# The RMS norm of the second mixer moved into the closing pass of the first layer's experts

### What is the reference?

```python
def rmsnorm(x, g):
    x32 = x.astype(jnp.float32)
    y = x32 * lax.rsqrt(jnp.mean(x32 * x32, axis=-1, keepdims=True) + EPS)
    return (y * g.astype(jnp.float32)).astype(x.dtype)

def modulate(h, shift, scale):
    return h * (1.0 + scale[:, None, :]) + shift[:, None, :]

# layer 0: x = x + gate * mixer(modulate(rmsnorm(x, norm_mix_g[0]), shift, scale))
#          x = x + gate * moe(modulate(rmsnorm(x, norm_ffn_g[0]), shift, scale))    -> x2
# layer 1: h = modulate(rmsnorm(x2, norm_mix_g[1]), shift, scale)                   <- this norm
#          x = x2 + gate * ssd_mixer(h, ...)      # h @ ssm_w_in comes first
#          then its experts
```

### What does the change do?

In the first layer `phase_experts` gets the four ring slots of the next weights as `ahead`, and its closing pass then does the norm, a tile at a time. `acc` is squared by ScalarE from on-chip memory as soon as a tile is summed (its squares go to the PSUM banks that the fold of that tile has left), VectorE normalises into `xn`, TensorE turns tile t-1 after the fold of tile t, and both engines evict tile t-1 after the sum of tile t. SyncE loads the modulation before the parts, and the four blocks of `ssm_w_in` after the last part. `phase_norm` for the second mixer and one `recycle` are gone; the second layer's experts run as before (`ahead` is empty).

```diff
...
         late = slots[:, W % 5, :]
         scale, shift = g.scale[:, 1, :], g.shift[:, 1, :]
+        next_scale, next_shift = g.scale[:, 0, :], g.shift[:, 0, :]
+        next_gain, next_more = sb("next_gain", [P, KD]), sb("next_more", [P, KD])
+        next_ss, next_ms, next_rstd = sb("next_ss", [P, NT]), sb("next_ms", [P, NT]), sb("next_rstd", [P, NT])
+        xn = g.work[:, 2:2 + NT, :]
         ident = const(g, "ident")
         parts = g.dram["parts"]
         fold_bank = lambda t, half: bank(g, 2 * t + half)
@@ -1500,6 +1506,11 @@
                 sp.wait_ge(s.down, 2 * last_user[W - 5] + 2)
                 sp.dma_start(late.rearrange("p (j n) -> p j n", j=KD),
                              g.dram["sh_w3"][layer].rearrange("(p j) n -> p j n", j=KD)).then_inc(f.sw3, 16)
+                if ahead:
+                    mod = lambda k: g.dram["mod"][1, k * D:(k + 1) * D]
+                    for dst, src in ((next_shift, mod(0)), (next_more[:, :], mod(1)), (next_gain[:, :], g.dram["norm_mix_g"][1])):
+                        sp.dma_start(dst, src.rearrange("(p j) -> p j", j=KD)).then_inc(a.mod, 16)
+                    sp.dma_start(g.gate_b[:, 0, :], mod(2).partition_broadcast(P)).then_inc(a.gate, 16)
                 sp.wait_ge(s.all_added, 1)
                 for c in range(2 * NT):
                     if c >= 3:
@@ -1510,6 +1521,10 @@
                         t = (c - 4) // 2
                         sp.wait_ge(s.summed, 2 * t + 2)
                         sp.dma_start(out_dram[t * P:(t + 1) * P, :], acc[:, t, :]).then_inc(s.store, 16)
+                for n, it in enumerate(ahead):
+                    load_half_block(g, sp, g.dram["ssm_w_in"], n, it)
+                if ahead:
+                    sp.wait_ge(a.gate, 16)
                 for t in range(NT - 2, NT):
                     sp.wait_ge(s.summed, 2 * t + 2)
                     sp.dma_start(out_dram[t * P:(t + 1) * P, :], acc[:, t, :]).then_inc(s.store, 16)
@@ -1791,9 +1806,20 @@
                     if n in (LOOP_AT - 1, NU - 1):
                         hidden_turn(n)
                         down(n)
+                def turn_next(t):
+                    pe.wait_ge(a.xn, t + 1)
+                    for j in range(KD):
+                        tr = pe.transpose(fold_bank(t, j // 4)[:, (j % 4) * P:(j % 4 + 1) * P], xn[:, t, j:D:KD], ident)
+                        if j % 4 == 3:
+                            tr.then_inc(a.tr, 1)
+
                 shared_up(3)
                 for t in range(NT):
                     fold(t)
+                    if ahead and t >= 1:
+                        turn_next(t - 1)
+                if ahead:
+                    turn_next(NT - 1)
 
             @block.scalar
             def _(act):
@@ -1860,6 +1886,24 @@
                     for k in range(2):
                         act.activation(diag[:, 2 * t + k, :], ident, ACT.Identity,
                                        scale=row_gate[:, TOPK - 2 + k, t:t + 1]).then_inc(s.diag, 1)
+
+                def evict_next(t):
+                    act.wait_ge(a.tr, 2 * t + 2)
+                    for j in range(4, KD):
+                        act.activation(hT[:, j, t * P:(t + 1) * P], fold_bank(t, 1)[:, (j - 4) * P:(j - 3) * P],
+                                       ACT.Identity, scale=next_scale[:, j:j + 1], bias=next_shift[:, j:j + 1]).then_inc(a.ev_a, 1)
+
+                if ahead:
+                    act.wait_ge(a.scaled, 1)
+                    for t in range(NT):
+                        act.wait_ge(s.summed, 2 * t + 2)
+                        act.activation(g.ps[:, 2 * t * BANK:2 * (t + 1) * BANK], acc[:, t, :], ACT.Square,
+                                       accum_out=next_ss[:, t:t + 1]).then_inc(a.sq, 1)
+                        if t >= 1:
+                            evict_next(t - 1)
+                        act.wait_ge(a.ms, t + 1)
+                        act.activation(next_rstd[:, t:t + 1], next_ms[:, t:t + 1], ACT.Sqrt).then_inc(a.rstd, 1)
+                    evict_next(NT - 1)
 
             @block.vector
             def _(dve):
@@ -2138,6 +2182,25 @@
                         hidden_turned(n)
                         weigh(n)
 
+                def evict_next(t):
+                    dve.wait_ge(a.tr, 2 * t + 1)
+                    for j in range(4):
+                        dve.tensor_scalar(hT[:, j, t * P:(t + 1) * P], fold_bank(t, 0)[:, j * P:(j + 1) * P],
+                                          next_scale[:, j:j + 1], next_shift[:, j:j + 1], ALU.mult, ALU.add).then_inc(a.ev_v, 1)
+
+                def normalise_next(t):
+                    at = next_ms[:, t:t + 1]
+                    follow = Chain(dve, a.chain, t)
+                    dve.wait_ge(a.sq, t + 1)
+                    follow(dve.tensor_scalar(at, next_ss[:, t:t + 1], 1.0 / D, EPS, ALU.mult, ALU.add))
+                    dve.reciprocal(at, at).then_inc(a.ms, 1)
+                    dve.wait_ge(a.rstd, t + 1)
+                    dve.tensor_scalar(xn[:, t, :], acc[:, t, :], next_rstd[:, t:t + 1], None, ALU.mult).then_inc(a.xn, 1)
+
+                if ahead:
+                    dve.wait_ge(a.mod, 48)
+                    dve.scalar_tensor_tensor(next_scale, next_more[:, :], 1.0, next_gain[:, :], ALU.add, ALU.mult).then_inc(a.scaled, 1)
+                    dve.wait_ge(a.scaled, 1)
                 dve.wait_ge(s.x, 16)
                 dve.wait_ge(s.gates, 1)
                 for t in range(NT):
@@ -2156,6 +2219,12 @@
                             last = dve.tensor_tensor(acc[:, t, :], acc[:, t, :], g.ps[:, 2 * t * BANK:2 * (t + 1) * BANK], ALU.add)
                         last.then_inc(s.summed, 1)
                         dve.wait_ge(s.summed, c + 1)
+                    if ahead:
+                        if t >= 1:
+                            evict_next(t - 1)
+                        normalise_next(t)
+                if ahead:
+                    evict_next(NT - 1)
 
@@ -2569,12 +2638,11 @@
     return f
 
 
-def ffn(g, tag, layer, f, x_dram, out_dram):
+def ffn(g, tag, layer, f, x_dram, out_dram, ahead=()):
 
     with g.nc.sbuf_tensor(f"w13_{tag}", [P, 4, 2 * SLOT], F32) as w13:
         f.w13 = w13
-        phase_experts(g, tag, layer, f, x_dram, out_dram)
-        recycle(g)
+        phase_experts(g, tag, layer, f, x_dram, out_dram, ahead)
 
 
 def even_layer(g):
@@ -2616,7 +2684,7 @@
     return f
 
 
-def ssd_layer(g):
+def ssd_layer(g, early):
     nc = g.nc
     with ExitStack() as mixer:
         mb = lambda n, sh, dt=F32: mixer.enter_context(nc.sbuf_tensor(n, sh, dt))
@@ -2629,8 +2697,6 @@
         with ExitStack() as scan:
             cb = lambda n, sh: scan.enter_context(nc.sbuf_tensor(n, sh, F32))
             d.x, d.BT, d.CT = cb("xs", [P, NT, DIN]), cb("BT", [P, SG, T]), cb("CT", [P, SG, T])
-            early = [g.ring.take(None) for _ in range(4)]
-            phase_norm(g, "mix1", 1, g.dram["x2"], 0, early)
             phase_ssd_in(g, d, early)
             recycle(g)
             g.ring.n = 0
@@ -2663,9 +2729,12 @@
         g.work = sb("work", [P, 6, D])
         phase_ada_head(g)
         f = even_layer(g)
-        ffn(g, "ffn0", 0, f, g.dram["x1"], g.dram["x2"])
-        f = ssd_layer(g)
+        g.ring.n = 1
+        early = [g.ring.take(None) for _ in range(4)]
+        ffn(g, "ffn0", 0, f, g.dram["x1"], g.dram["x2"], early)
+        f = ssd_layer(g, early)
         ffn(g, "ffn1", 1, f, g.dram["x3"], g.dram["out"])
+        recycle(g)
```

More of the change, by code:

```diff
@@ L1391, in load_first, with phase_experts @@
     load_up(f, g, eng, layer, 3, 3)
-def phase_experts(g, tag, layer, f, x_dram, out_dram):
+def phase_experts(g, tag, layer, f, x_dram, out_dram, ahead):
     nc = g.nc
@@ L1404, in phase_experts @@
              "hidden", "hturn", "hturned", "down", "weighted", "added", "done", "wfree", "passed", "chain")
+    if ahead:
+        a = sems(g, "norm_mix1", "mod", "gate", "scaled", "sq", "ms", "rstd", "xn", "tr", "ev_a", "ev_v", "chain")
     w13_full, w2_full = f.w13_full, f.w2_full
```

### Where does the old version spend its time?

One profiled execution on the slowest core, in us unless ns is written; L12 is line 12 of the kernel. 1 busy time (PEld: TensorE's weight loads), 2 busy tenths in 40 slices (PEclk: granted clock), 3 DMA queues, 4 the chain that ended last, 5 costly groups with the idle time before them and its releaser, 6 DMA issues. The chain is left out here.

```text
span 2542.4 us, 25207 instructions
## 1 busy us (share of the span) xinstructions
PE 2320.6 (91%) x8408; PEld 1128.7 (44%) x8409; DVE 1054.9 (41%) x2197; ACT 547.3 (22%) x1518; POOL 373.3 (15%) x395
## 2 busy tenths in 40 slices
PE   6999789999999899974999998959999999989996
PEld 1433555444444344422444446844544444434432
DVE  1799873633333222343003224961363333322225
ACT  2113371111111111102012216930111111111110
POOL 0350460011111111100000001300011111111110
PEclk8999899999999999987999998979999999999998
DMA  6966203899999799976222202012389989989977
GB/s 230 349 234 230 74 24 128 328 355 391 351 393 382 321 414 413 393 275 242 73 76 71 79 2 83 2 67 96 144 339 393 374 336 403 388 328 418 410 315 318
DMA packets 159936, 651.01 MB, mean 256 GB/s; under 512 B 27018, under 2 KB 28202, under 8 KB 123454
## 3 DMA queue, kind: packets, MB, share of 16 engines
q1 hardware_dynamic: 98080, 456.40, 45.9%
q10 hardware_dynamic: 32640, 125.84, 12.6%
q0 software_dynamic: 29088, 67.16, 6.7%
HBM read 623.04 MB, written 65.06 MB: 271 GB/s over the span
## 5 line engine op out<-in xcount | busy, mean ns | idle before, releaser
L1693 PE MATMUL ps<-w_ffn,work 128*128 128x512 f32 (+1 forms) x2080 | 703.1, 605 | 25.6 <-issue 17.2
L1693 PEld LDWEIGHTS ps<-w_ffn,work 128*128 128x128 f32 (+1 forms) x2080 | 272.4, 166 | 388.3 <-issue 388.2
L1719 PE MATMUL ps<-ring,moe_ffn_hidT 128*128 128x512 f32 (+1 forms) x1040 | 357.3, 601 | 4.1 <-DVE moe_ffn_hidT L2012 2.2
L2006 DVE TENSOR_TENSOR moe_ffn_hid<-moe_ffn_hid,ps 128x256 f32<-128x256 f32 x98 | 41.3, 421 | 601.2 <-ACT moe_ffn_hid L1819 601.1
L1819 ACT ACTIVATE moe_ffn_hid<-ps 128x256 f32<-128x256 f32 x98 | 37.7, 384 | 938.8 <-PE ps L1693 938.8
L1542 POOL DMA_INDIRECT parts_scratch<-work,moe_ffn_index_out x98 | 99.1, 1012 | 943.8 <-DVE work L2022 923.1
L2231 PE MATMUL ps<-hT,ring 128*128 128x512 f32 x512 | 222.5, 592 | 0.0
L2022 DVE TENSOR_TENSOR work<-ps,gate_b 128x512 f32<-128x512 f32 x196 | 135.3, 691 | 168.0 <-PE ps L1719 168.0
L1719 PEld LDWEIGHTS ps<-ring,moe_ffn_hidT 128*128 128x128 f32 (+1 forms) x1040 | 130.2, 165 | 161.6 <-issue 158.3
L2302 DVE SCALAR_TENSOR_TENSOR work<-ps,work 128x511 f32<-128x511 f32 (+2 forms) x96 | 71.9, 749 | 269.5 <-ACT work L2268 267.3
L591 PE MATMUL ps<-ring,hT 128*128 128x512 f32 (+1 forms) x384 | 168.5, 591 | 2.4 <-PEq L313 2.4
(11 more groups left out here) (373 smaller groups left out, 2329.1 us busy)
## 6 DMA issues: line engine op xcount, KB each, us to landing
w_ffn<-exp_w_dram SPq DMA_DIRECT2D x260, 1024.0 KB, 13.1
ring<-exp_w_dram ACTq DMA_DIRECT2D x120, 1024.0 KB, 16.8
work<-ada_w_dram SPq DMA_DIRECT2D x40, 1024.0 KB, 5.1
w_ffn<-parts_scratch SPq DMA_DIRECT2D x16, 2048.0 KB, 10.2
ring<-ssm_w_in_dram SPq DMA_DIRECT2D x24, 1024.0 KB, 5.1
ring<-even_w_in_dram SPq DMA_DIRECT2D x10, 1024.0 KB, 7.7
ring<-exp_w_dram SPq DMA_DIRECT2D x10, 1024.0 KB, 12.2
ring<-ada_w_dram SPq DMA_DIRECT2D x8, 1024.0 KB, 12.1
```

The lines of the kernel that those rows point to most:

```text
L1693: mm = pe.matmul(bank(g, 2 + n % 2)[k * part:(k + 1) * part, :].rearrange("p (w n) -> p w n", w=2), rowsT[:, n % 2, j, k * part:(k + 1) * ...
L1719: mm = pe.matmul(bank(g, 5 + half)[k * part:(k + 1) * part, :], hidT[:, n % 2, j * P + k * part:j * P + (k + 1) * part], slots[:, (u.w + k ...
```

### How long did it take before?

| what | us |
|---|---|
| median of 3 runs | 2542.41 (2541.13 to 2544.59) |
| the profiled execution's own time | 2544.26 |
| its span in the profile | 2542.4 |
| TensorE matmuls busy in it | 2320.6 (91%) |
| VectorE busy | 1054.9 (41%) |
| ScalarE busy | 547.3 (22%) |
| closing pass, from VectorE's first to last operation of it | 1114.85 to 1163.16 |
| `phase_norm` of the second mixer, from its first DMA issue to its last eviction | 1167.46 to 1187.65 |
| first matmul of `phase_ssd_in` (L2231) | 1197.69 |

### What was predicted before the run?

A chain through every engine was taken as the bound: last sum at about 1171.7 us, tail to 1179.3, plus 10.0 gives matmuls at 1189.3 instead of 1197.69, 8.4 gained; forecast 2534 us, range 2528 to 2541.

### What happened to the run time?

Run time stayed within half a per cent, down by 0.3%.

| | before | after |
|---|---|---|
| device time, median of 12 runs each | 2544.78 us (2541.13 to 2547.40) | 2536.60 us (2531.74 to 2543.25) |
| ratio, 95% interval | | 0.997 (0.996 to 0.9981) |
| the profiled execution's own time; its span | 2544.26; 2542.4 | 2536.80; 2535.0 |
| matmuls busy in it | 2320.6 | 2319.1 |

A forecast was written before the change was run, and what follows sets the result against it.

The forecast's parts named there:

- The gain at the next mixer: At the next mixer's first matmul: start at about 1189.3 us instead of 1197.69, a gain of 8.4 us.
- The main cause: Between last sum and next mixer's matmuls, 34.5 us: store, barrier, reload and the norm in one piece are removed.
- The pass gives part of it back, in VectorE's order: Closing pass: three insertions cost 12.3 us, old waits absorb 3.7, and the last sum moves to about 1171.7.
- 4.1 us for the norm of one tile in the pass: VectorE after each tile: square 1.06, evictions 1.46 or table load 1.28, root, hand-overs about 0.9, normalising 0.69.
- the tail from last sum to last eviction: Behind the last sum: one more 4.1 us, eight transposes of about 2.0, four evictions of 1.46, to 1179.3.
- the rest of the kernel was taken as unchanged: After the next mixer's first matmul: the forecast gave no term for any change there.
- Ten us for the next stage's small loads would stay: From the last eviction's end to the next mixer's first matmul: the same 10.0 us as before.
- The weights would be in time: Next mixer's weights, issued behind the last part in the closing pass, should be there in time; no size given.
- The way to end slower, a table swap at every tile: ScalarE, closing pass: Square and Sqrt swap tables, 1.28 us each way; insertions cost 7 a tile; about 2548 us; slower 0.07.

### Why was the prediction right, and where its sum was not?

The forecast was 2534 us, faster by 8.4; measured are 2536.60 and 8.2. The mechanism is the one that was forecast. The gain at the next mixer was sized too small, by 3.4 us, and a loss of about the same size further on was not foreseen, so that the total agrees within 0.2 us is luck. Times "of the pass" count from VectorE's first operation of the closing pass.

- **The main cause.** The gain is that the second mixer's norm no longer goes through DRAM and over a barrier. Before, the first square started 7.56 us after the last tile was summed; after, 0.03 us. With the norm of all four tiles in one piece behind the pass, squares included, but on the sums on chip, the next mixer's matmuls started 8.4 us earlier than before, out of the 11.8 of the whole change. (The weights were issued early in that run too, and its last sum came 1.2 us later than before, so 8.4 is a net figure.) In the whole change the 24.5 us from last sum to last eviction became 7.0.
- **The pass gives part of it back, in VectorE's order.** This was forecast, and holds. Ahead of the last two tiles' sums VectorE waited 2.87 and 0.83 us for the fold before, and not at all after. The last sum came at 54.1 us of the pass instead of 48.3. With the norm moved behind the sums, and the weights left where they were, it came at 47.6; with the weights issued only in the next stage it stayed at 54.1.
- **The step that was mis-sized: 4.1 us for the norm of one tile in the pass.** It measured 3.46, 3.37 and 3.36. The sum for VectorE's insertion had a square, four evictions and 0.9 us of hand-overs ahead of the normalisation; the trace has 1.03 and 1.48 in the 2.70 us from the sum's end to the normalisation's start (1144.33 to 1147.03), which leaves 0.2 for the root and all hand-overs, as VectorE makes the mean while ScalarE evicts. At the first tile, with the table load in place of the evictions, it leaves 0.5. Three insertions cost 10.2 us and not 12.3; 3.7 were absorbed by the old waits, and 0.7 came from a first tile that ended earlier. So the last sum moved by 5.8 us, where 8.5 were forecast, and the tail from last sum to last eviction took 7.0, where about 7.6 were (its eight transposes, put at about 2.0, took 1.97). The matmuls started 11.8 us earlier, not 8.4.
- **The step that was missing: the rest of the kernel was taken as unchanged.** From the first matmul of the next mixer to the end the kernel before took 1344.7 and 1340.7 us in two profiles, and the kernel after 1348.7 and 1349.0, with the same code there. Of the 4.0 us between the first two profiles, 3.4 lie in one place, around the router's matmuls ahead of the second experts. Of the 8.3 between the second two, 3.8 lie there and 4.0 ahead of the scan (347.6 against 351.6). So the total came out near because an insertion sized too high stood against a loss that was not foreseen.
- **Ten us for the next stage's small loads would stay.** They did: 9.9.
- **The weights would be in time.** They were: the matmuls ran without a wait for them. Issued in the next stage instead, they made the matmuls wait 2.6 us and start 2.0 later. What was not seen is that they stand ahead of the last store of x2 in the queue. With the weights issued early in the kernel before, its norm's stage kept and only the clearing of semaphores ahead of it left out, the stage's end waited for that store, which landed 8.1 us after its issue instead of 2.6. The first matmul came 3.3 us later, and the kernel was slower (ratio 1.0017, 1.0003 to 1.0031). In the kernel after the last store landed 4.8 us after its issue, inside the 7.0 of the norm's tail, so it cost nothing.
- **The way to end slower, a table swap at every tile, did not happen.** The pass has one table load of 1.28 us, before the first root; squares, evictions and roots then alternate without another. The Trainium skill, "ScalarE: Activation LUTs", section "Table sets: the hidden batching unit", says that cheap functions such as identity are in every set; that the evictions between roots needed no load agrees. The 2548 us given for this way are also more than its terms add up to: three insertions of 7 less 3.7, another 7, 2.0 and 1.46 behind, and the same 10.0 put the first matmul 3.2 us later than before, at about 2546 us in all; the rest had no term.

Tile by tile was not what paid. With the norm behind the last sum, and only the squares alongside the pass, the matmuls started 1.8 us earlier still (69.2 against 71.0 us of the pass), and the kernel took 2535.84 us (ratio to before 0.996, 0.9945 to 0.9974). The timed intervals of the two overlap, so that this form is better is read from one profile of it for the stretch and not shown for the kernel.

What is open is why the router's matmuls ran slower. The granted clock there was lower in both profiles of the kernel after (0.59, against 0.92 and 0.97 before), but the code is the same. A kernel that differed from it only in the time of its weights did not show it (6.3 us for the stretch, against 9.95), and the kernel before with its weights issued early, the norm's stage kept, did (10.2). Not taken apart either is what the change gains by leaving out one clearing of semaphores, and by loading the modulation before the parts.

### What carries over to other kernels?

When a stage reads back what the stage before has just stored, count the time from the last result to the first use of it; here taking out store, barrier and reload, with the next weights issued early, gave 8.4 of the 11.8 us by which the next matmuls came earlier, and the overlap of the norm with the pass the other 3.4. Work moved into a pass costs what it adds to the engine that sets the pass's pace: here ScalarE's squares in the pass cost it nothing (last sum at 47.6 us with them, 48.3 in the kernel before), and the rest was cheaper behind the pass than in it. Ahead of a store that a stage's end waits for, put no large loads into the same queue, unless other work covers its landing.

### What did the runs show of the hardware?

The 512 KB store took 2.6 us from issue to landing behind little, and 8.1 us with 4 MB of weights issued from the same engine ahead of it; the first is the kernel before, the second that kernel with its weights issued early and its norm's stage kept. In the kernel after, with the same weights ahead of it, it took 4.8.

TensorE's granted clock, far behind the change, differed between kernels with the same code in that place. Two stretches of the windows view, kernel before (columns: window, us, busy times, PEclk, DMA share, GB/s), to be compared with the two of the kernel after under them:

```profile
1812.00:1818.00 6.00, 6.00 (x28) 3.61 (x27) 1.58 (x3) 0.16 (x1) 0.00 (x0) 1.00 0.01 3
1818.00:1827.40 9.40, 6.36 (x49) 5.90 (x48) 3.58 (x12) 3.56 (x11) 0.00 (x0) 0.92 0.28 112
```

```profile
1803.00:1809.00 6.00, 6.00 (x28) 3.61 (x27) 1.58 (x3) 0.16 (x1) 0.00 (x0) 1.00 0.01 3
1809.00:1821.80 12.80, 9.75 (x49) 9.08 (x48) 3.59 (x12) 3.55 (x11) 0.00 (x0) 0.59 0.21 83
```

In the first of the two stretches TensorE was busy without a gap, at 1.00 in both, which is the 2.4 GHz level. Then the same 49 matmuls were granted 0.92 in the one and 0.59 in the other, close to the 1.2 GHz level. TensorE's timeline shows it on the router's matmuls, before:

```profile
1820.11 1.97 PE L1229 MATMUL ps<-out_mix_router,hT 128*128 128x64 f32 x16 [1.15 <-ACT hT L1272]
1821.91 1.09 PE L1221 MATMUL ps<-consts,work 128*128 128x128 f32 x8
```

and after:

```profile
1811.10 3.43 PE L1229 MATMUL ps<-out_mix_router,hT 128*128 128x64 f32 x16 [1.14 <-ACT hT L1272]
1814.33 1.91 PE L1221 MATMUL ps<-consts,work 128*128 128x128 f32 x8
```

The wait ahead of them was the same, 1.15 and 1.14 us. In the repeated profiles the 16 matmuls took 1.97 and 3.37 us. So a change in one stage can be paid for or helped by the clock in another, by some 3 us here, which is a good part of what was to be measured.
